# Two or three weight loads in flight instead of as many as the ring holds, at the end of the stream

## The chip, the cores and the metric

The kernel runs on all 8 cores of one Trainium2 chip. Each core computes its own 64 of the 512 positions and reads all weights for itself. The metric is the device time of the slowest core, in microseconds (us), as the median of several runs. The profile is one execution, and its page shows the slowest of its cores.

## What is computed

Two layers of a streaming encoder, in float32. Each layer is a token mixer (causal pooling and windowed attention, merged by gates) and a SwiGLU feed-forward network, and a final RMSNorm follows:

```python
def reference(x, ...):
    for l in range(DEPTH):                       # 2
        h = rmsnorm(x, norm_mix[l])
        proj = h @ w_in[l]
        ...
        a = multiscale_pool(u, pool_w[l], pool_scale[l]) @ w_branch_pool[l]
        q, k = rope(q, pos), rope(k, pos)
        b = swa_sink_attention(q, k, v, sinks[l]) @ w_branch_attn[l]
        gates = jax.nn.sigmoid(h @ w_gate[l] + b_gate[l])
        g_a, g_b = gates[..., :D_MODEL], gates[..., D_MODEL:]
        x = x + (g_a * a + g_b * b) @ w_out[l]
        h2 = rmsnorm(x, norm_ffn[l])
        x = x + (jax.nn.silu(h2 @ w_ffn_gate[l]) * (h2 @ w_ffn_up[l])) @ w_ffn_down[l]
    return rmsnorm(x, norm_final)
```

x is (1, 512, 1024), the hidden width of the feed-forward part is 2816. The weights of both layers come to about 114 MB, which every core reads once.

## The kernel before

**The stream.** All weights are laid out on the host as one stream of 111 loads (`CHUNKS`), in the order in which TensorE uses them. Most are 1 MB (128 partitions of 2048 floats), eight are 0.75 MB, two are half a MB: these are the last two, 109 and 110. Loads 0 to 53 belong to layer 0, the rest to layer 1. Loads 85 to 110, which the change touches, are the later part of layer 1: the strips of the gate and up matrices that are left (the 0.75 MB loads are 91 to 98), and from load 99 on the down projection.

**The ring.** A load goes to slot n % 12 of a ring of 12 slots in SBUF (`ring`, `SLOTS`). Each slot has a semaphore `landed`; a load raises it by 16, one for each DMA engine that has brought its part, and so a load is whole when all 16 have. Load n may be issued when the work on load n - 12 is done: in layer 0 VectorE counts it with `lo_ready`, in layer 1 TensorE counts it with `products`.

**The queues.** All loads of the stream are issued by SP, one after the other, in the loop at L298 to L309. Behind them SP issues the two loads of the final gain (`fgain`, L312) and, when VectorE is done, the two stores of the output (L316).

**Layer 1.** TensorE takes the loads in order (`take`): it waits for `landed` of the slot and does 8 matmuls of 64 output rows each (`folded`, L611) with a 1 MB load, 4 with a load of half a MB. Nothing else of size runs at the end. The down projection adds up in one PSUM bank over its 12 loads. When the last is in, VectorE adds the residual (L1339), ScalarE squares, VectorE sums, TensorE adds the halves (L964), the root is taken, and VectorE scales by `rstd` and `fgain` (L1351).

Of the kernel before, what the change touches and what calls it, by code (L numbers as in the profile page):

```python
# [45 lines left out]
SLOTS = 12  # L46
# [85 lines left out]
CHUNKS = weight_chunks()  # L132
# [6 lines left out]

PLAIN = [0, 1, 2, 3] + [n for n, (label, _) in enumerate(CHUNKS) if label in ((0, "ffn_gate", 0), (0, "ffn_up", 0))][0:2]  # L140
SPLIT = [n for n, (label, _) in enumerate(CHUNKS) if label[0] == 0 and n not in PLAIN]


def trunk(nc, x_main, x_extra, stream, consts, pool_w, gate_bias, final_gain, out):
    ctx = ExitStack()
    with ctx:
# [117 lines left out]
        def sem(name):  # L264
            return ctx.enter_context(nc.semaphore(name))

        landed = [sem(f"landed{i}") for i in range(SLOTS)]
# [27 lines left out]
        @block.sync  # L295
        def _(sp):
            sp.dma_start(x[:], x_main).then_inc(x_in, 16)
            for n, w in enumerate(WIDTHS):  # L298
                if n >= SLOTS:

                    if n - SLOTS in SPLIT:
                        sp.wait_ge(lo_ready, SPLIT.index(n - SLOTS) + 1)
                    else:
                        sp.wait_ge(products, n - SLOTS + 1)
                if n == SLOTS + 1:

                    sp.wait_ge(e_done, 1)
                sp.dma_start(ring[:, n % SLOTS, 0:w], stream[OFFSETS[n]:OFFSETS[n + 1]].rearrange(  # L308
                    "(p w) -> p w", w=w)).then_inc(landed[n % SLOTS], 16)  # L309
            for h in range(2):  # L310

                sp.dma_start(fgain[h * HALF:(h + 1) * HALF], final_gain[h:h + 1].to_broadcast([HALF, BANK])  # L312
                             ).then_inc(fgain_in, 16)
            for h, half in enumerate(HALVES):
                sp.wait_ge(S[1]["x_done"], h + 3)
                sp.dma_start(out[:, half], mix[:, half]).then_inc(out_sent, 16)  # L316
            sp.wait_ge(out_sent, 16 * 2)

        @block.scalar
        def _(act):  # L320
# [10 lines left out]
            def move(dst, src, scale=1.0):  # L331
                return nc.scalar.activation(dst, src, ACT.Copy, scale=scale)  # L332

            def split_hi(j):

                n = SPLIT[j]
                act.wait_ge(landed[n % SLOTS], 16 * (n // SLOTS + 1))
                if j >= HI_SLOTS:

                    act.wait_ge(products, SPLIT[j - HI_SLOTS] + 1)  # L340
                move(w_hi[:, j % HI_SLOTS, 0:WIDTHS[n]], ring[:, n % SLOTS, 0:WIDTHS[n]]).then_inc(hi_ready, 1)

            for l in range(DEPTH):
# [119 lines left out]
                if l == 0:  # L463
# [28 lines left out]
                    move_behind = {4 * i + 30: i for i in range(5)} | {48: 5}  # L492
                    for j in range(len(SPLIT)):
                        n = SPLIT[j]
                        split_hi(j)
# [938 lines left out]
```

## Time and profile before

| | us |
|---|---|
| median of 3 runs | 365.66 |
| lowest, highest | 364.44, 370.02 |
| span of the profiled execution, slowest core (1) | 363.1 |
| spans of all cores in it | 358.2 to 363.1 |

TensorE is busy in 90% of that span, VectorE in 44%, ScalarE in 39%, GpSimd in 9%. The stream takes 93.7% of what the 16 DMA engines have in time, and the core moves 116.07 MB at a mean of 320 GB/s.

The span runs from the first to the last instruction of a core. The time of a run lies 1.3 us (lowest) to 2.6 us (median) above this span. Shares of busy time are means over stages with different limits, so the end of the span has to be looked at by itself.

### The profile page before, as it was taken

What the parts mean: (1) busy time and instruction counts of PE and PEld (TensorE: products, weight loads), DVE (VectorE), ACT (ScalarE), POOL (GpSimd) and SP (SyncE); (2) the same over time, 40 slices, a digit from 0 to 9 for tenths busy, and PEclk for the clock granted to TensorE, in tenths of its full rate; (3) what the DMA queues carried; (4) which work ended last, traced back from release to release, by engine and by line L of the source; (5) the groups of instructions that cost most, each with busy time, mean ns of one, the idle gap of its engine ahead of it and who ended that gap; (6) DMA issues with size and microseconds to landing.
All of it is one profiled execution on the core that took longest, in us unless ns stands there. A gap on an engine that the chain in (4) does not pass through costs nothing.

```text
span 363.1 us, 3611 instructions; the slowest of 8 cores (358.2 to 363.1 us)
## 1 busy us (share of the span) xinstructions
PE 325.1 (90%) x1443; PEld 189.2 (52%) x1443; DVE 160.7 (44%) x164; ACT 142.6 (39%) x142; POOL 34.0 (9%) x45
## 2 busy tenths in 40 slices
PE   7696999988989899999999999999999978777764
PEld 7263377755764687777987765432233322221111
DVE  1325253994988589888988830131120000000002
ACT  3307465475565577777777341221022010102001
POOL 3422920151000000000000004000000000000000
PEclk9699998999999999999999999999988888888887
DMA  6999999999997999999999999999999999999970
GB/s 181 321 341 342 344 343 335 338 334 344 331 339 231 269 317 338 336 345 341 344 342 349 344 318 324 341 347 340 345 344 344 341 351 309 341 343 337 341 239 32
DMA packets 17240, 116.07 MB, mean 320 GB/s; under 512 B 2036, under 2 KB 2420, under 8 KB 4296
## 3 DMA queue, kind: packets, MB, share of 16 engines
q1 hardware_dynamic: 16576, 114.30, 93.7%
q10 hardware_dynamic: 520, 1.51, 1.5%
q8 instruction: 11, 0.18, 0.2%
q0 software_dynamic: 128, 0.03, 0.1%
q14 instruction: 5, 0.04, 0.0%
HBM read 115.57 MB, written 0.26 MB: 319 GB/s over the span
## 4 chain that ended last, share of the span: by engine, by line
PE 59%; DMA 24%; DVE 10%; issue 2%; ACT 2%; SPq 1%; POOL 1%; DVEq 0%; ACTq 0%
DMA ring<-stream 24%; PE psum L611 17%; PE psum L577 11%; PE psum L578 10%; PE psum L579 10%; DVE w_lo L1089 6%; PE psum L568 3%; PE psum L558 3%; ACT w_hi L332 2%; PE psum L669 1%; PE psum L672 1%; POOL probs L1052 1%; SPq L308 1%; PE psum L716 1%; PE psum L804 1%
## 5 line engine op out<-in xcount | busy, mean ns | idle before, releaser
L1089 DVE TENSOR_TENSOR w_lo<-ring,w_hi 128x2048 fp32r<-128x2048 f32 x48 | 109.8, 2296 | 40.1 <-PE psum L579 30.9
L332 ACT ACTIVATE w_hi<-ring 128x2048 fp32r<-128x2048 f32 x48 | 91.5, 1915 | 37.9 <-PE psum L579 33.2
L611 PE MATMUL psum<-ring,nT 128*64 128x512 f32 (+2 forms) x288 | 68.6, 617 | 7.1 <-DMA ring<-stream 6.9
L577 PE MATMUL psum<-w_hi,n_lo 128*128 128x512 f32 (+1 forms) x124 | 49.1, 396 | 4.9 <-DVE w_lo L1089 3.1
L578 PE MATMUL psum<-w_lo,n_hi 128*128 128x512 f32 (+1 forms) x124 | 47.8, 385 | 0.0
L579 PE MATMUL psum<-w_hi,n_hi 128*128 128x512 f32 (+1 forms) x124 | 47.6, 384 | 0.0
L611 PEld LDWEIGHTS psum<-ring,nT 128*64 128x64 f32 x288 | 21.3, 148 | 47.2 <-issue 45.6
L611 PE MATMUL psum<-ring,hT 128*64 128x512 f32 x88 | 25.4, 710 | 8.4 <-DMA ring<-stream 8.3
L577 PEld LDWEIGHTS psum<-w_hi,n_lo 128*128 128x128 f32 x124 | 23.6, 191 | 13.4 <-issue 5.8
L1261 DVE SCALAR_TENSOR_TENSOR gate<-psum,rstd,gate 128x512 f32<-128x512 f32 (+2 forms) x9 | 6.3, 703 | 53.4 <-PE psum L611 53.4
L600 PE MATMUL psum<-ring,nT 128*128 128x512 f32 (+1 forms) x56 | 23.9, 582 | 3.7 <-DMA ring<-stream 3.7
L579 PEld LDWEIGHTS psum<-w_hi,n_hi 128*128 128x128 f32 x124 | 23.7, 191 | 5.0
L578 PEld LDWEIGHTS psum<-w_lo,n_hi 128*128 128x128 f32 x124 | 23.8, 192 | 4.0
L454 ACT ACTIVATE gate<-psum,rstd 128x512 f32<-128x512 f32 (+2 forms) x9 | 5.8, 641 | 36.2 <-PE psum L611 36.2
L611 PEld LDWEIGHTS psum<-ring,hT 128*64 128x64 f32 x88 | 6.1, 153 | 26.6 <-DMA ring<-stream 18.7
L600 PEld LDWEIGHTS psum<-ring,nT 128*128 128x128 f32 x56 | 11.3, 207 | 13.7 <-issue 13.1
L577 PE MATMUL psum<-w_hi,h_lo 128*128 128x512 f32 x44 | 17.6, 401 | 0.0
L579 PE MATMUL psum<-w_hi,h_hi 128*128 128x512 f32 x44 | 17.2, 391 | 0.0
L578 PE MATMUL psum<-w_lo,h_hi 128*128 128x512 f32 x44 | 17.2, 391 | 0.0
L1007 POOL TENSOR_TENSOR turn_cos<-kv,con 128x128 f32<-128x128 f32 x2 | 2.6, 1296 | 150.9 <-ACT kv L332 150.9
L1339 DVE TENSOR_TENSOR xf<-psum,xf 128x256 f32<-128x256 f32 x2 | 0.8, 420 | 33.7 <-PE psum L611 33.7
L541 ACT ACTIVATE sq<-xf 128x256 f32<-128x256 f32 x2 | 0.7, 417 | 28.9 <-DVE xf L1339 28.9
(185 smaller groups left out, 329.7 us busy)
## 6 DMA issues: line engine op xcount, KB each, us to landing
ring<-stream SPq DMA_DIRECT2D x101, 1024.0 KB, 15.1
ring<-stream SPq DMA_DIRECT2D x8, 768.0 KB, 28.5
ring<-stream SPq DMA_DIRECT2D x2, 512.0 KB, 32.3
con<-consts ACTq DMA_DIRECT2D x1, 608.0 KB, 15.4
x<-x_main SPq DMA_DIRECT2D x1, 512.0 KB, 6.2
poolw<-pool_w ACTq DMA_DIRECT2D x1, 512.0 KB, 20.0
xe<-x_extra ACTq DMA_DIRECT2D x1, 256.0 KB, 10.6
fgain<-final_gain SPq DMA_DIRECT2D x2, 128.0 KB, 27.3
```

The source lines that it names most:

```text
L308: sp.dma_start(ring[:, n % SLOTS, 0:w], stream[OFFSETS[n]:OFFSETS[n + 1]].rearrange("(p w) -> p w", w=w)).then_inc(landed[n % SLOTS], 16)
L332: return nc.scalar.activation(dst, src, ACT.Copy, scale=scale)
L454: nc.scalar.activation(silu[:, i % 2, 0:w], psum[:, B_GU[i % 2][0], 0:w], ACT.Silu, scale=rstd[:]).then_inc(s["silu_done"], 1)
L558: return nc.tensor.transpose(psum[:, bank, n * width:(n + 1) * width], src, ident[0:width, 0:width])
L568: mm = nc.tensor.matmul(psum[:, bank, 0:width], lhs(k0 + i), w[:, i, :], start=start and i == 0, stop=stop and i == w.shape[1] - 1)
L577: nc.tensor.matmul(out, lhs_lo[:, k, :], hi, start=start, stop=False)
L578: nc.tensor.matmul(out, lhs_hi[:, k, :], lo, start=False, stop=False)
L579: return nc.tensor.matmul(out, lhs_hi[:, k, :], hi, start=False, stop=stop)
L600: mm = nc.tensor.matmul(dst, plain[:, k, :], chunk[:, at + i, :], start=first, stop=last)
L611: mm = nc.tensor.matmul(psum[h * HALF:(h + 1) * HALF, bank, 0:width], lhs(k), w[:, 2 * i + h, :], start=k == k_first, stop=k == k_last)
L1089: nc.vector.tensor_tensor(w_lo[:, j % LO_SLOTS, 0:WIDTHS[n]], ring[:, n % SLOTS, 0:WIDTHS[n]], w_hi[:, j % HI_SLOTS, 0:WIDTHS[n]].bitcast( ...
L1261: nc.vector.scalar_tensor_tensor(hid[:, i % 2, 0:w], psum[:, B_GU[i % 2][1], 0:w], rstd[:], silu[:, i % 2, 0:w], ALU.mult, ALU.mult).then_ ...
```

## The change

Loads 85 to 98 are issued only when the load three before them has landed, loads 99 to 110 only when the load two before them has. The wait is for the full count of 16 on the slot of that earlier load. The wait for a free slot stays, ahead of it. The order, sizes and places of the loads stay, and so does every other engine's program.

```diff
+IN_FLIGHT = {n: 3 if n < len(CHUNKS) - 12 else 2 for n in range(len(CHUNKS) - 26, len(CHUNKS))}
...
                 if n == SLOTS + 1:
 
                     sp.wait_ge(e_done, 1)
+                if n in IN_FLIGHT:
+                    before = n - IN_FLIGHT[n]
+                    sp.wait_ge(landed[before % SLOTS], 16 * (before // SLOTS + 1))
                 sp.dma_start(ring[:, n % SLOTS, 0:w], stream[OFFSETS[n]:OFFSETS[n + 1]].rearrange(
                     "(p w) -> p w", w=w)).then_inc(landed[n % SLOTS], 16)
```

## Rows read from the trace of the kernel before

**Rows 1.** The page, core 1: busy tenths of the DMA engines, GB/s, 40 slices

```profile
DMA  6999999999997999999999999999999999999970
GB/s 181 321 341 342 344 343 335 338 334 344 331 339 231 269 317 338 336 345 341 344 342 349 344 318 324 341 347 340 345 344 344 341 351 309 341 343 337 341 239 32
```

**Rows 2.** The view of the cores: span and mean granted clock of TensorE

```profile
core 1: 363.1 us, clock 0.932
core 2: 361.2 us, clock 0.968
```

**Rows 3.** The chain that ended last, core 1, from 300 us: start, us, what

```profile
290.00 62.61 DMA ring<-stream x2
...
352.65 4.46 PE psum L611 x16
...
360.00 0.48 DVE mix L1351
```

**Rows 4.** Timeline of core 1, matmuls: start, us, what [idle before <- its releaser]

```profile
329.98 2.33 PE L611 MATMUL psum<-ring,hT 128*64 128x512 f32 x8 [0.94 <-DMA ring<-stream]
...
348.29 2.33 PE L611 MATMUL psum<-ring,hT 128*64 128x512 f32 x8 [1.01 <-DMA ring<-stream]
```

**Rows 5.** Waits of SP's queue, core 1, 300 to 327 us: total, times, longest

```profile
SPq L308 <- PE psum L611: 19.8, 10, 4.6
```

**Rows 6.** Line L308, core 1, its last three loads, 108 to 110

```profile
L308 SPq DMA_DIRECT2D ring<-stream x3: 2542/2589/2595, 318.4 to 323.6; - x3
...
DMA to landing us min/median/max: 31.6/33.0/34.2
```

**Rows 7.** Stretches of core 1; at the end: TensorE's clock, DMA share, GB/s

```profile
343.00:350.00 7.00, 5.63 (x24) 1.26 (x19) 0.00 (x0) 0.00 (x0) 0.00 (x0) 0.81 0.97 335
350.00:357.00 7.00, 4.97 (x20) 1.21 (x16) 0.00 (x0) 0.00 (x0) 0.00 (x0) 0.81 0.24 71
```

**Rows 8.** Core 2: the same stretch, and its last two groups of matmuls

```profile
350.00:357.00 7.00, 4.35 (x19) 1.22 (x19) 1.51 (x4) 0.75 (x2) 0.00 (x0) 1.00 0.45 158
...
350.44 2.90 PE L611 MATMUL psum<-ring,hT 128*64 128x512 f32 x12 [1.21 <-DMA ring<-stream]
354.12 1.08 PE L611 MATMUL psum<-ring,hT 128*64 128x512 f32 x4 [0.79 <-DMA ring<-stream]
```

**Rows 9.** Line L308, core 1, three loads issued with two others in flight

```profile
L308 SPq DMA_DIRECT2D ring<-stream x3: 327/328/328, 99.7 to 107.1; - x3
...
DMA to landing us min/median/max: 8.2/9.0/9.8
```

**Rows 10.** Line L308, one load each: cores 1, 1, 7 and 6, nearly empty queue

```profile
L308 SPq DMA_DIRECT2D ring<-stream x1: 328/328/328, 114.1 to 114.1; - x1
...
DMA to landing us min/median/max: 5.9/5.9/5.9
...
L308 SPq DMA_DIRECT2D ring<-stream x1: 328/328/328, 118.0 to 118.0; - x1
...
DMA to landing us min/median/max: 6.8/6.8/6.8
...
L308 SPq DMA_DIRECT2D ring<-stream x1: 327/327/327, 112.8 to 112.8; - x1
...
DMA to landing us min/median/max: 6.1/6.1/6.1
...
L308 SPq DMA_DIRECT2D ring<-stream x1: 328/328/328, 116.3 to 116.3; - x1
...
DMA to landing us min/median/max: 6.6/6.6/6.6
```

**Rows 11.** The page's issues, core 1: count, KB each, median us to landing

```profile
fgain<-final_gain SPq DMA_DIRECT2D x2, 128.0 KB, 27.3
out<-mix SPq DMA_DIRECT2D x2, 128.0 KB, 1.8
```

## The prediction

> **What bounds the kernel now.** I read the page's slices first: the DMA engines are full in nearly every slice, and move 309 to 351 GB/s in the 24 slices ahead of the last two, where the figure falls to 239 and 32 [rows 1]. Then the view of the cores: the time is that of core 1, 363.1 us, and core 2 is 1.9 us behind it [rows 2]. Then the chain that ended last: from 290.0 to 352.6 us it is one piece of weight loads, then 4.46 us of matmuls, then the final norm [rows 3]. The timeline of TensorE shows how the chain looks inside: each group of eight matmuls (2.33 us) waits for its load; the first group of the rows starts at 329.98 and the seventh at 348.29, so a 1 MB load lands every 18.31 / 6 = 3.05 us [rows 4]. The queue of SP, whose waits I read next, waits only for matmuls that free a slot [rows 5]; by then 10 or 11 loads are in flight, since a load lands 31.6 to 34.2 us after its issue [rows 6], and 33 / 3.05 = 10.8. So the end is set by the rate of the stream and by when its last three loads (108 of 1 MB, 109 and 110 of half a MB) are whole.
>
> A load is whole when all 16 DMA engines have delivered their part. Load 108, issued at 318.4, lands at 352.6; load 110, issued at 323.6, at 355.2 [rows 6]. Yet the DMA engines of core 1 are only 24% busy from 350 to 357 us, at 71 GB/s, after 97% in the seven before [rows 7]: most have finished, and a few bring the rest. Those few finish their last MB in 355.2 - 352.6 = 2.6 us, faster than 3.05, once the others are quiet. The lag is therefore a share of a common supply, at least in part, and a supply can be shared otherwise.
>
> **The change, part by part.** No load, byte or matmul is removed or moved. Added are 26 waits on SP, ahead of loads 85 to 110. Fourteen of them (85 to 98) leave three loads in flight, twelve (99 to 110) leave two.
>
> *The wait instructions:* some tens of ns on a queue that already waits 19.8 us in 27 of its time [rows 5]: nothing. The older wait for a slot ends earlier than the new one in this stretch, so the new one takes its place. If a load were ready to flow only after such a wait and nothing else were in flight, each would cost all of its latency, 5.9 us [rows 10]; the cover is the one or two loads that still flow.
>
> *Three in flight, 14 loads:* from 99.7 to 107.1 us core 1 issued three loads with only two ahead of them, 0.1 to 0.9 us after the third last had landed: nearly what the change asks. They landed after 9.8, 9.0 and 8.2 us, the first at 109.5 and the last at 115.3 [rows 9], 2.9 us apart. Latency over three is 3.0 in the mean. With loads of 0.75 MB (91 to 98) the two ahead still last 4.6 us. Cost: nothing, bounds 0 and (9.8 / 3 - 3.05) x 14 = 3.1 us if the worst were the rule. I take 0.
>
> *Two in flight, 12 loads, eleven MB-lengths in all, since the last two are halves:* load n is issued when n-2 has landed, so two loads take one latency. The nearest rows are loads issued with one or none ahead, after the stall near 113 us: 5.9 and 6.8 us in core 1, 6.1 in core 7, 6.6 in core 6 [rows 10]. Half of each is 2.95, 3.4, 3.05 and 3.3; the mean is 3.18, against 3.05. I take the mean, as none of the rows is the steady state: 0.13 x 11 = 1.4 us lost. Bounds: half of 5.9 would gain 0.1 x 11 = 1.1; half of 6.8 costs 0.35 x 11 = 3.9. The reason that it might cost nothing: the first part of a latency lies beside the load ahead, and the engine that lags has that load still to finish. Only engines that are ahead fall idle.
>
> The Trainium skill, "DMA: Bandwidth & Descriptors", section "Anatomy of one DMA — SWDGE (gpsimd) path", fits a transfer as about 2.0 us plus its bytes at 436 GB/s. By that an estimate for 1 MB is 4.4 us, 2.2 for each of two in flight, and this part would cost nothing; the trace differs, with 5.9 to 6.8 us under shared load.
>
> *What the wait gives back:* it is for all 16 engines, so none can run further ahead than the loads in flight allow. If all ended together, the 71 GB/s x 7 us = 497 kB after 350 [rows 7] would take 497 / 344 = 1.4 us (344 kB/us being 1.049 MB in 3.05 us): until 351.4, not 355.2. Some spread stays. Core 2 shows how little it can be: 158 x 7 = 1106 kB after 350, 3.2 us, level end 353.2, last group of matmuls started at 354.1 [rows 8]: 0.9 us. With 0.9 left, core 1 has load 108 at 351.4 - 3.05 + 0.9 = 349.3 and load 110 at 352.3. TensorE's 16 matmuls need 4.4 us from 349.3: 353.7, not 357.1 [rows 3]. The tail after that (357.1 to 363.1) is untouched. Core 1 would end at 359.7. But core 2, whose spread is already small, gains nothing (with a spread of 0.4, 0.5 us) and ends at 361.2 [rows 2]: it becomes the slowest. So the gain is 1.9 us, bounds 0 (engines that lag for reasons of their own) and 2.4.
>
> *Queued behind the waits:* the two loads of the final gain, of 128 KB, now go out after load 110, when 108 has landed, near 350 us instead of 326. Today they land 27.3 us after issue, behind the queue; the two stores of equal size take 1.8 us [rows 11]. Even at 5.9 us plus 0.7 for the two issues they are there by 356.6, and the first use is at 360.0 [rows 3], which could move to 357: hidden. Without that cover every us late would be a us. The stores at the end wait for VectorE, as before.
>
> **Sum.** 363.1 - 1.9 + 1.4 = 362.6 us of span, 0.5 less. The median of the runs shown is 365.66, 2.6 above the profiled span; I keep that distance: 365.2 us.
>
> **The rivals.**
> *A. Levelled, a little lost (the forecast):* span 361.5 to 363.3. Chance 0.45.
> *B. No bubble at all:* the lagging engines are never idle and speed up as they did in the last MB. Span 361.2 at most and 360.7 at least, -1.9 to -2.4; with 1.1 us of gain from shorter queues, -3.5: 362.2 to 363.8 us. For it: the 2.6 us for the last MB. Against: half of three of the four latencies is not below 3.05. Chance 0.22.
> *C. The queue runs dry (the other side):* with two in flight the next load comes 6.6 us or more after the release, so every one lands 3.3 to 3.4 us after the other. Place: loads 99 to 110. Price: 0.25 to 0.35 x 11 = 2.8 to 3.9 us, less up to 1.9. It decides from 0.17 us a load on (1.9 / 11). Result +0.9 to +3.9: 366.6 to 369.6 us. For it: 6.6 and 6.8. Against: those came out of a stall of all cores, with every queue starting anew. Chance 0.23.
> The skill speaks for C in the same page's "Rules for kernel authors": issue a transfer early and wait late, since the fixed cost then overlaps. The trace agrees as to the direction (three in flight cost nothing, two are at the edge).
> *D. It does nothing:* the lagging engines have a rate of their own, the wait only stops the others, and whole loads land as before. 365.7 us. For it: the 3.05 us rate is that of the last engine, with queues full all the time. Against: again the last MB in 2.6 us. Chance 0.08.
> The same page says, in the section on the iDMA fabric, that a bulk load runs at the pace of its slowest engine; by that rule, D.
> What is left, 0.02, is anything large.
>
> **How the numbers follow.** Everything costed here lies within 4 us, and 2% is 7.3 us, about what a measurement of this kernel can tell from no change. So: within 2% 0.96, faster 0.02, slower 0.02. The range goes from B's lower end to most of C: 362.2 to 368.6; A's own is 364.1 to 365.9.
>
> **What would show it.** In the profile after: issue to landing near 9 us for loads 85 to 98 and 6 to 6.8 us for 99 to 110, instead of 31.6 to 34.2 as for the last three. SP's load instructions, 2.5 us long in the last three [rows 6], back to 0.33 as in [rows 9]. TensorE's groups of eight every 3.1 to 3.2 us after load 99; every 3.3 or more is C, 3.05 is B. In the seven us in which the last load lands, the DMA share of core 1 should fall from near full to nothing within 2 us; if it tapers over 5 us as now, the levelling failed. The slowest core should be one like core 2. The prediction is wrong if the span is under 360.7 or over 364.5, or if the last scaling waits for the gain's load.

## The result, and the profile after

| | before | after |
|---|---|---|
| median, us (6 runs each) | 365.07 | 369.81 |
| span of the profiled execution, slowest core | 363.1 | 366.9 (its time 369.05) |
| spans of the cores | 358.2 to 363.1 | 363.6 to 366.9 |

The changed kernel is slower: its ratio to the kernel before is 1.0137, 95% interval [1.0103, 1.0171], or 4.7 us between the medians; runs in the chip's slower state, in which the cores of one die take longer, are left out of the ratio. The forecast was 365.2 us, with a range up to 368.6. The slowest core of the profiled execution is now core 0.

The slices of the page, core 0, answer to [rows 1]:

```profile
DMA  7999999999996899999999999999999999898981
GB/s 213 319 348 337 347 342 347 342 337 329 317 314 230 252 314 339 335 336 349 347 348 338 340 333 309 336 345 349 339 340 352 345 340 307 282 339 285 305 290 41
```

From the 35th slice on the busy share and the rate are no longer level: 282, 339, 285, 305 GB/s where there were 341, 343, 337, 341, and 290 in the 39th. The engines, full in these slices before, now have gaps.

The chain that ended last, core 0 from 318 us (start, us, what), answers to [rows 3]:

```profile
318.66 0.02 SPq L314
...
318.70 7.17 DMA ring<-stream
...
325.94 7.64 DMA ring<-stream
...
333.64 6.85 DMA ring<-stream
...
340.55 6.67 DMA ring<-stream
...
347.29 6.59 DMA ring<-stream
...
353.94 5.53 DMA ring<-stream
...
359.51 1.10 PE psum L618 x4
```

That is the loss itself. The chain runs through SP's new wait: each link is a load that was issued when the load two before had landed, and its whole latency lies on the chain. From 318.66 to 353.88 us five links carry ten loads, 7.04 us for two, 3.52 us each, against 3.05 [rows 4]. The last link is load 110: issued at 353.94, when 108 is whole, landed 5.53 us later. Then TensorE takes 1.1 us, and the norm and the stores 6.3 us (6.0 before).

Line L315 (L308 before) shows what became of [rows 6]; these are ten loads of core 1:

```profile
L315 SPq DMA_DIRECT2D ring<-stream x10: 327/328/328, 312.4 to 343.2; - x10
...
DMA to landing us min/median/max: 6.7/7.0/7.3
```

The issues take 0.33 us again, and a load lands after 7 us instead of 31. The matmuls of core 1 (start, us, what, idle before) answer to [rows 4]:

```profile
326.62 1.94 PE L618 MATMUL psum<-ring,hT 128*64 128x512 f32 x8 [2.44 <-DMA ring<-stream]
329.07 1.94 PE L618 MATMUL psum<-ring,hT 128*64 128x512 f32 x8 [0.51 <-DMA ring<-stream]
333.50 1.94 PE L618 MATMUL psum<-ring,hT 128*64 128x512 f32 x8 [2.50 <-DMA ring<-stream]
335.92 1.94 PE L618 MATMUL psum<-ring,hT 128*64 128x512 f32 x8 [0.48 <-DMA ring<-stream]
340.73 1.94 PE L618 MATMUL psum<-ring,hT 128*64 128x512 f32 x8 [2.87 <-DMA ring<-stream]
```

The loads land in pairs, 2.4 us and then 4.4 to 4.8 us apart. The second of a pair was already queued and follows at once; the first found its queue empty on many engines. By the packet records 7 to 9 of core 1's 16 engines are at work between 327.3 and 328.8 us, behind the issue of a load at 326.6.

And the stretch 320 to 345 us of core 1, before and then after (the last three numbers are TensorE's clock, DMA share, GB/s):

```profile
320.00:345.00 25.00, 19.16 (x73) 4.82 (x69) 0.62 (x1) 1.98 (x3) 0.00 (x0) 0.81 1.00 344
```

```profile
320.00:345.00 25.00, 15.67 (x67) 4.01 (x65) 0.00 (x0) 1.98 (x3) 0.00 (x0) 1.00 0.86 291
```

In the mean of the 8 cores the share falls from 1.00 to 0.925 and the rate from 341.5 to 306.4 GB/s, 10.3%. So 7.5% is engines without work. The rest is slower packets, a packet being what one engine moves at a time: the mean packet of 8 KB takes 0.395 us instead of 0.384.

The trace records, for each load, when each of the 16 engines brought its part. From these, in the mean of the 8 cores (per MB: the time between two loads being whole, divided by the MB between them; lag: from the first to the last engine of a load):

```
                     loads 85-98   loads 99-108   108 to 110   lag 85-98   lag 99-108   mean span
                     us per MB     us per MB      us           us          us           us
before               3.16          3.14           3.22         3.3         3.5          360.6
changed kernel       3.08          3.50           5.25         2.0         1.4          365.1
changed again (e5)   3.10          3.56           4.82         1.9         1.5          365.4
```

The three stages add up: 12 MB x (3.08 - 3.16) = -1.0 us, 10 MB x (3.50 - 3.14) = +3.6 us, 5.25 - 3.22 = +2.0 us, together +4.6; the mean span grew by 4.5. These are single executions, and stages of the same form differ between them: where two whole loads were in flight (the changed kernel, e3, e4, e5) loads 99 to 108 took 3.50 to 3.64 us per MB.

### The profile page after: what moved, and what is told of

The parts are those of the page before. It is cut to its first block, busy times and chain, and to the rows that moved or that the text cites. A ratio compares the mean times of both kernels' runs of the same rounds, so it can differ in the third digit from the quotient of the medians.

```text
span 366.9 us, 3637 instructions; the slowest of 8 cores (363.6 to 366.9 us)
## 1 busy us (share of the span) xinstructions
PE 316.8 (86%) x1443; PEld 188.9 (51%) x1443; DVE 160.7 (44%) x164; ACT 142.7 (39%) x142; POOL 36.2 (10%) x45
## 4 chain that ended last, share of the span: by engine, by line
PE 50%; DMA 33%; DVE 10%; issue 3%; ACT 1%; POOL 1%; SPq 1%; DVEq 0%
DMA ring<-stream 33%; PE psum L584 11%; PE psum L585 10%; PE psum L586 10%; PE psum L618 8%; DVE w_lo L1096 5%; PE psum L575 3%; PE psum L565 2%; PE psum L676 1%; PE psum L679 1%; ACT w_hi L339 1%; POOL probs L1059 1%; PE psum L723 1%; SPq L315 1%; PE psum L773 1%
## 5 line engine op out<-in xcount | busy, mean ns | idle before, releaser
L618 PE MATMUL psum<-ring,nT 128*64 128x512 f32 (+2 forms) x288 | 60.7, 553 | 10.7 <-DMA ring<-stream 10.5
L585 PE MATMUL psum<-w_lo,n_hi 128*128 128x512 f32 (+1 forms) x124 | 48.6, 392 | 0.0
L618 PEld LDWEIGHTS psum<-ring,nT 128*64 128x64 f32 x288 | 19.7, 136 | 45.0 <-issue 41.4
L618 PE MATMUL psum<-ring,hT 128*64 128x512 f32 x88 | 23.0, 643 | 16.9 <-DMA ring<-stream 16.9
```

What stands on the lines that cost most here:

```text
L585: nc.tensor.matmul(out, lhs_hi[:, k, :], lo, start=False, stop=False)
L618: mm = nc.tensor.matmul(psum[h * HALF:(h + 1) * HALF, bank, 0:width], lhs(k), w[:, 2 * i + h, :], start=k == k_first, stop=k == k_last)
```

## The experiments

Theory after the result: two loads in flight are too few, since the queue runs dry while the next load is on its way, and the last two loads add one bare latency. The levelling works but pays little. Rivals were that any such wait costs, that both limits together do it, and that only the very end matters.

**e1: three in flight throughout.**

```diff
-IN_FLIGHT = {n: 3 if n < len(CHUNKS) - 12 else 2 for n in range(len(CHUNKS) - 26, len(CHUNKS))}
+IN_FLIGHT = {n: 3 for n in range(len(CHUNKS) - 26, len(CHUNKS))}
```

> Three in flight for all of loads 85 to 110, none held to two. Theory 'two run dry' (the first load of each pair lands late, 3.50 us per MB instead of 3.14, and load 110 starts only when 108 is whole): both losses go, about 5.6 us on a core's end, and the 1 us that loads 85 to 98 gained in the changed kernel (3.08 us per MB against 3.16) stays. Time 0 to 2 us below the kernel before, ratio 0.995 to 1.000. Rival 'any wait for landings costs' (the wait instruction or the shallow queue as such): slower than before by at least half of the change's loss, ratio 1.006 or more. In the rows: issue to landing near 8 to 9 us to the end, loads 99 to 108 at 3.1 us each.

Measured: ratio to the kernel before 0.9982 [0.9956, 1.0007]. In its trace loads 99 to 108 take 3.13 us per MB, and 110 lands 3.5 us after 108. Core 1, ten loads of the last stage (318.0 to 345.3 us), and the stretch 320 to 345 us:

```profile
L315 SPq DMA_DIRECT2D ring<-stream x10: 327/328/328, 318.0 to 345.3; - x10
...
DMA to landing us min/median/max: 8.2/9.1/10.8
```

```profile
320.00:345.00 25.00, 19.43 (x67) 5.14 (x67) 0.62 (x1) 1.98 (x3) 0.00 (x0) 0.77 1.00 337
```

The whole loss is gone with the step from two to three. A wait for landings costs nothing as such. What shows that three are enough is the pace, 3.13 us per MB as without any limit (3.14). The latency over the depth says nothing by itself: since each load goes out when the one three before has landed, 9.1 / 3 = 3.03 has to come near the pace, and 7.0 / 2 = 3.5 does so too in the changed kernel.

**e2: the limit of two alone.** `range(len(CHUNKS) - 12, len(CHUNKS))`, all at two; loads 85 to 98 free.

> Only loads 99 to 110 are held, at two in flight; loads 85 to 98 go as before the change. Theory 'two run dry': the loss is that of the changed kernel, with the 1 us of the other part missing: ratio to the kernel before 1.014 to 1.018. Rival 'the step from three to two': if the loss came from both limits together, this one loses clearly less, ratio under 1.008.

Measured: 1.0162 [1.0119, 1.0206], inside what the theory gave. The limit of three has no part in the loss.

**e3: the last two loads set free.** The range ends at `len(CHUNKS) - 2`.

> The changed kernel, but the last two loads, 109 and 110 of half a MB, go out without a wait for landings, right behind 108. In the changed kernel the time from the landing of 108 to that of 110 was 5.25 us in the mean of the cores, against 3.22 before. Theory: 110 is issued 3 us earlier and lands 2.5 to 3 us after 108; a core's end gains about 2 us over the changed kernel (0.5 less where TensorE, which needs 4 us from 108 on, is then the last), ratio to the kernel before 1.008 to 1.011. Rival 'only the rate of 99 to 108 matters': no change against the changed kernel, 1.013 or more.

Measured: 1.0139 [1.0096, 1.0182], where 1.008 to 1.011 was expected. By the time alone that is the rival's figure (1.013 or more). In the trace the step did what it should: 110 lands 3.56 us after 108, not 5.25, and from the landing of 108 to the end of the span 10.8 us pass in the mean of the cores, against 12.6 in the changed kernel, 12.3 in e5 and 10.6 before. But loads 99 to 108 took 3.64 us per MB in this execution, and the slowest core, 372.4 us, is 4 us behind the mean. The 1.7 us are shown in the last stage and not in the time of the slowest core.

**e4: two in flight for all 26 loads.**

> Two in flight for all of loads 85 to 110. Theory: 12 MB more at 3.50 us instead of 3.08 us per MB cost 5 us on top of the changed kernel's 4.7: time 9 to 11 us above the kernel before, ratio 1.025 to 1.030. The 0.75 MB loads (91 to 98) suffer more than in proportion, since a latency has a part that does not shrink with the size; 1.035 if that part is half of it. Rival 'loss only at the end' (loads 99 to 110 are special, the earlier ones are covered by TensorE's backlog): ratio under 1.018.

Measured: 1.0344 [1.0308, 1.0381]; the upper figure expected. Loads 85 to 98 now take 3.79 us per MB. Core 1, six loads of 0.75 MB (302.0 to 317.2 us):

```profile
L315 SPq DMA_DIRECT2D ring<-stream x6: 327/328/328, 302.0 to 317.2; - x6
...
DMA to landing us min/median/max: 5.3/5.7/5.9
```

All cores taken together it is 6.0 us for 0.75 MB and 6.9 us for 1 MB: a quarter less to move shortens the latency by 13%, so that two of the smaller loads cost more per MB. The loss is not a matter of the end of the kernel.

**e5: the changed kernel again,** as a yardstick on the chip of e6 to e8.

> The changed kernel itself once more, on the chip of the three runs that follow, as their yardstick. Expected ratio to the kernel before 1.012 to 1.018; in its rows 6.8 to 7.0 us from issue to landing for loads 99 to 108 and 3.5 us per MB.

Measured: 1.0139 [1.0096, 1.0181].

**e6: one at a time, loads 99 to 108.**

```diff
+IN_FLIGHT = {n: 3 if n < len(CHUNKS) - 12 else 1 for n in range(len(CHUNKS) - 26, len(CHUNKS) - 2)}
```

> Loads 99 to 108 one at a time; 85 to 98 at three as in the changed kernel, 109 and 110 without a wait for landings. It measures a load's latency with nothing ahead of it. Theory 'the queue runs dry while the next load is on its way': if 2.0 to 2.3 us of a load's time does not move bytes, a load alone takes 2.2 us plus 2.5 to 3.3 us, so 4.7 to 5.5 us, and loads 99 to 108 land that far apart: the span grows by 12 to 20 us over the changed kernel's. Rival 'the engines are slow after a pause' (the slow first packets cost more than the flight itself): 6 us or more per load, span +25 us or more. Half of this latency would say that two in flight need not lose (2.4 to 2.8 us per load); that they lose 3.5 would then come from the two loads not overlapping as they could.

Measured: 388.47 us in a single run; the slowest core's span is 386.5 us, 16.8 more than e5's 369.7, inside what the theory gave. Core 1, nine loads:

```profile
L315 SPq DMA_DIRECT2D ring<-stream x9: 327/328/328, 320.1 to 360.7; - x9
...
DMA to landing us min/median/max: 4.7/4.9/6.1
```

A load alone takes 4.9 us (5.1 in the mean of the cores). The packet records split it: 1.0 us from the issue to the first packet, then 16 first packets of 0.76 us in the mean, later ones of 0.31 to 0.32 us, eight packets for each engine. So 2.5 us move bytes (8 x 0.31) and 2.4 to 2.6 us do not. The Trainium skill, "DMA: Bandwidth & Descriptors", section "Anatomy of one DMA — SWDGE (gpsimd) path", fits about 2.0 us fixed plus the bytes at 436 GB/s for transfers that GpSimd issues, by which an estimate for 1 MB is 4.4 us; the trace, with loads issued by SP, lies half a us above. Half of 4.9 is 2.5 us, less than the 3.05 of the stream: by the latency of an empty queue two in flight would lose nothing. They do lose, since with a second load under way the latency is 7 us. Why it grows so far this run does not show, and the theory's words "the queue runs dry" don't explain it fully.

**e7: half steps, on 64 partitions.** Loads 99 to 108 as two transfers, each with a semaphore of its own, 2 MB in flight as before:

```diff
+                if n in HALVED:
+                    sp.dma_start(ring[0:64, n % SLOTS, 0:w], src[0:64]).then_inc(landed[n % SLOTS], 16)
+                    if n - 2 in HALVED:
+                        sp.wait_ge(landed_b[n % 2], 16 * ((n - HALVED[0]) // 2))
+                    sp.dma_start(ring[64:P, n % SLOTS, 0:w], src[64:P]).then_inc(landed_b[n % 2], 16)
+                    continue
```

> As the changed kernel, but loads 99 to 108 go out as two transfers of 64 partitions each with a semaphore of their own, each issued when the same half of the load two before has landed. In flight are 2 MB as before, released in steps of half a MB. Theory 'coarse steps': with two whole loads the release comes only when the slowest of 16 engines ends a whole MB, and the next MB starts late by the fixed part; with half steps three halves (1.5 MB, 4.6 us) are still queued when the next is issued instead of 1 MB (3.05 us), so the queue doesn't run dry: 3.1 to 3.2 us per MB, and the change's loss shrinks to the 2 us of the last two loads, ratio 1.004 to 1.010. Rival 'bytes in flight': 2 MB are too few however they are cut, 3.4 to 3.6 us per MB, ratio 1.012 or more.

Measured: 1.0511 [1.0434, 1.0588] and 5.04 us per MB, beyond both readings. Core 1, 320 to 345 us:

```profile
320.00:345.00 25.00, 13.03 (x39) 3.65 (x41) 0.00 (x0) 1.98 (x3) 0.00 (x0) 0.79 1.02 220
```

The engines are never idle and yet move 220 GB/s: their 8 KB packets take 0.60 us instead of 0.38. Transfers to 64 partitions run at under two thirds of the rate. The Trainium skill, same page, "Rules for kernel authors", asks for 128 partitions for maximum bandwidth; the trace agrees, with 220 against 344 GB/s. As a test of the step size the run is worthless.

**e8: four in flight for all 26 loads.**

> Four in flight for all of loads 85 to 110. Theory: like three in flight it costs nothing, since three ahead last 9 us; the lag of the slowest engine is held to about two loads instead of one. Ratio to the kernel before 0.995 to 1.001, 3.05 to 3.15 us per MB, issue to landing near 12 us. If the gain came from levelling alone it would be a little less than with three in flight (0.998).

Measured: 0.9986 [0.9957, 1.0016]. 3.13 us per MB in the last stage, lag 2.7 us.

**e9, e10: half steps on all partitions, half the columns each** (`ring[:, n % SLOTS, 0:w // 2]` from `src[:, 0:w // 2]`, and the other half). In e10 the last two loads are free as well.

> The half steps once more without what spoiled the run on 64 partitions (there every 8 KB packet took 0.6 us instead of 0.31, with the engines full). Loads 99 to 108 go out as two transfers of all 128 partitions and half the columns (4 KB rows), each issued when the same half of the load two before has landed; 2 MB in flight as in the changed kernel. Theory 'coarse steps let the queue run dry': 3.1 to 3.25 us per MB in place of 3.5, the 1.6 to 2 us of the last two loads stay, ratio to the kernel before 1.004 to 1.009. Rival 'bytes in flight': 3.4 to 3.6 us per MB, ratio 1.012 or more.

> The same half steps, and loads 109 and 110 without a wait for landings. Both losses of the changed kernel are then gone by the theory: ratio 0.997 to 1.003, 110 lands 3.2 to 3.6 us after 108. Rival 'bytes in flight': 1.008 or more.

Measured: 1.0123 [1.005, 1.0196] and 1.0143 [1.0059, 1.0227], at 3.69 and 3.65 us per MB. Against the theory of coarse steps, but each half reads 4 KB out of every 8 KB, so the read pattern could be at fault. Setting the last loads free again does not show in the time, while in the trace 110 lands 3.3 us after 108 instead of 4.8, and the end comes 10.8 us after 108 instead of 12.3.

**e13: the same half steps, each half in one piece.** The host lays out each chunk of loads 99 to 108 as two blocks:

```diff
+        if len(parts) in HALVED:
+            chunk = np.concatenate([chunk[:, 0:SLOT // 2].reshape(-1), chunk[:, SLOT // 2:].reshape(-1)])
         parts.append(chunk.reshape(-1))
```

> Half steps for loads 99 to 108 as in e9, 2 MB in flight, but the host lays each half out on its own in the stream, so a half reads half a MB in one piece (in e9 it read 4 KB out of every 8). In e9 the engines of core 1 were full (0.99) and still moved 309 GB/s, in the rows as slow packets. Reading 'e9 lost by its own access pattern': here 3.1 to 3.3 us per MB, ratio 1.004 to 1.009 (the last two loads still cost 1.6 to 2 us), and coarse steps are the cause after all. Reading 'too few bytes in flight': still 3.45 us per MB or more, ratio 1.010 or more, so the size of a step is not the cause.

**e14: its control, 3 MB in flight in half steps.** The same, with `IN_FLIGHT` of e1 and three semaphores in place of two.

> The control for e13: the same split transfers and layout, with 3 MB in flight in half steps, and three in flight for the last two loads too. If splitting as such costs nothing: as three whole loads in flight, 3.1 to 3.2 us per MB, ratio 0.996 to 1.001. If the split transfers are slower by themselves: 3.3 us per MB or more, ratio above 1.004, and e9, e10 and e13 say nothing about the depth.

Measured: e13 1.0111 [1.0072, 1.0149], 3.42 us per MB; e14 1.0024 [0.9994, 1.0054], 3.16 us per MB. The stretch 320 to 345 us of core 1, e13 and then e14:

```profile
320.00:345.00 25.00, 16.10 (x63) 4.79 (x61) 0.00 (x0) 1.98 (x3) 0.00 (x0) 0.93 0.97 297
```

```profile
320.00:345.00 25.00, 15.97 (x67) 4.89 (x67) 0.43 (x1) 1.98 (x3) 0.00 (x0) 1.00 1.01 346
```

The control's pace shows that split transfers are not slow by themselves; its ratio is a little above what was expected, but not clear of 1. So e13 speaks: with finer steps the engines are hardly idle any more (0.97 here, 0.975 in the mean of the cores, against 0.925), and still the stream runs at 305.6 GB/s, where the changed kernel had 306.4. The packets have become slower instead: they are of 4 KB here and take 0.208 us in the mean, 0.416 for 8 KB, against 0.193 in e14. The pace of 3.42 us lies between what the two readings gave (3.1 to 3.3, and 3.45 or more), the ratio in the second. So the coarse step is not the main cause; at most it has a part, as 3.42 is below the 3.50 to 3.64 of whole loads. With 2 MB in flight the core got 287 to 306 GB/s in the means of these executions, cut or whole; whether that shows as empty queues or as slow packets depends on the cut. With 3 MB it got 338 to 343. How much of e9's loss came from its read pattern stays open: its pace is 0.55 us per MB above that of the kernel before, e13's 0.28, while the ratios, 1.0123 and 1.0111, don't differ.

**e11, e12, e15: versions that might beat both.** e11 is e1 with the last two loads free. e12 holds three in flight from load 63 on, 48 loads instead of 26: `range(DONE[1, 'gate', 0], len(CHUNKS))`. e15 is e12 once more.

> Three in flight for loads 85 to 108, loads 109 and 110 without a wait for landings. Tried as a version that may beat both. Three in flight throughout came to 0.998 with an interval that holds 1. Expected 0.996 to 1.000: a few tenths of a us from the last two loads at most.

> Three in flight from load 63 on (48 loads instead of 26), so the lag of the slowest engine never grows. If 3.08 to 3.12 us per MB against 3.16 in loads 85 to 98 came from the shorter queue, 20 more loads gain up to 1 us more: ratio 0.994 to 0.998. If it came only from paying back a lag that had grown, there is nothing more to gain: 0.998 to 1.000.

> The kernel of e12 a second time, three in flight from load 63 on, since its interval [0.9928, 0.9996] only just left out 1. If the gain is real: 0.994 to 0.999 again. If it was chance: an interval that holds 1 well inside, centre 0.998 to 1.001.

Measured: e11 0.9972 [0.9933, 1.0011], e12 0.9962 [0.9928, 0.9996], e15 0.9989 [0.9954, 1.0024]. The gain of e12 is not confirmed by its repeat. The five measurements with three or four whole loads in flight (e1, e8, e11, e12, e15) lie between 0.996 and 0.999: if levelling gives something, it is 0.4 to 1.4 us, and only one of the five intervals leaves out 1. None of them is shown to beat the kernel before.

## Why the prediction was wrong

The forecast was a span 0.5 us shorter; the mean span grew by 4.5 us. Of the 5 us between them, 2.3 come from the ten loads 99 to 108 (1.3 forecast, 3.6 measured), 1.9 from the last two (0.1 and 2.0), and 0.9 from the gain (1.9 forecast, 1.0 measured in loads 85 to 98). By its own signs the outcome is C: the loads come every 3.5 us after load 99, and the span, 366.9 us, is over 364.5.

**What bounds the kernel.** Right. The stream's rate and the landing of the last loads set the end. A change of the rate went into the time in full: 4.6 us in the stages, 4.5 in the spans.

**The wait instructions.** Right: 0.33 us per issue, and e1 shows that the waits as such are free.

**Three in flight at no cost.** Right. The pace was 3.08 us per MB in place of 3.16, which is 1.0 us over 12 MB; but in the other runs with three in flight there it was 3.06 to 3.14, and in e2, where these loads were free, 3.14 in the mean of cores 4 to 7, so a gain of this size is not shown. Issue to landing was 9.1 us in the mean for the 1 MB loads there, the 9 us named.

**Two in flight, 3.18 us per MB.** This is the step that failed: the term of 1.4 us measured 3.6 on loads 99 to 108 alone. I took the mean of four latencies, 5.9, 6.1, 6.6 and 6.8 us [rows 10]. In the steady state with one whole load ahead it is 6.9 us in the mean of the cores, 7.0 on the chain. The four rows had one load ahead too, but one that landed 1.2 us (for 5.9), 2.4 (6.1), 3.2 (6.6) and 2.1 us (6.8) later, where in the changed kernel it lands 3.3 us later in the mean. The same stall has seven loads with a single load ahead that landed 2.1 us later or more: they took 6.1 to 7.4 us, 6.6 in the mean, which would have given 3.3 us a load and 2.7 us of loss. And core 6 has one issued with 3.2 us of work ahead, in two loads, that took 7.1:

```profile
L308 SPq DMA_DIRECT2D ring<-stream x1: 328/328/328, 112.4 to 112.4; - x1
...
DMA to landing us min/median/max: 7.1/7.1/7.1
```

So the four rows had less ahead than the change leaves, and all came from a stretch in which core 1 moved 231 and 269 GB/s [rows 1], not 340. How much each of the two did is not shown. The pace that I set them against was low as well: 3.05 us is that of six steps, and over loads 99 to 108 core 1 had 3.18 before the change, all cores 3.14. The reason given for a low price, that only engines that are ahead fall idle, was wrong as well: 7.5% of all engine time was idle, and it was not made up elsewhere, since an engine that is busy in this stage is no faster than before (0.395 us a packet, 0.384 before).

**The last two loads.** A term that I mis-sized by its form. I counted 109 and 110 as one MB-length at 0.13 us. In truth the wait of 110 for the whole of 108 puts a bare latency behind 108, 5.25 us in the mean (4.8 in e5) in place of 3.2: 2.0 us (1.6). I had weighed TensorE's 4.4 us behind 108 as the longer of the two, and it no longer is. Two landings after each other were the thing to write down here, not a rate.

**What the wait gives back, 1.9 us.** One half of the mechanism is right: the lag of the last engine fell from 3.5 to 1.4 us. That the end comes forward by it is not shown. With the cost taken away, in e1, what remains is 0.7 us with an interval that holds zero. The kernel before brought core 1's last MB in 2.6 us, and in e1 it takes 3.4 us there: part of what levelling saves is lost again. Also, the slowest core need not be the one with the largest lag: in the profiled execution before, that was core 0 (5.6 us), and it ended 2.0 us ahead of core 1.

**The final gain's loads.** Right, on core 0: issued at 354.3 and 354.9, landed 3.8 to 5.1 us later, first used at 363.8.

**The rivals.** C came nearest, the queue that runs dry with 3.3 to 3.4 us per load; it had 0.23 and an upper end of 369.6 us, and the loads came slower still, every 3.5 us. That its figure for the time, 369.6, is so near the measured 369.81 is in part luck: it had no term for the last two loads. Its deciding point of 0.17 us a load was set against a gain of 1.9 us that wasn't there. B and D are out, B since the loss is there, D since the lag did shrink. The sentence of the Trainium skill that went with C ("DMA: Bandwidth & Descriptors", "Rules for kernel authors": issue early, wait late) agrees with the outcome at a depth of two; at three (e1) the trace shows no cost.

What stays open: why 2 MB in flight get at most 306 GB/s when a load alone lands in 5 us. Half of 5 is less than 3.05, so latency and pace alone would allow the full rate. That all cores burst and pause, and slow each other in the bursts, would fit the slower packets, but it is a guess, as no run here has fewer cores loading. Releasing a load on the landing of the first engine instead of the last was not tried.

## What to carry to other kernels

To bound loads in flight, lower the depth until the pace of the stream leaves that of the unlimited one: here it is 3.13 us per MB at four and at three, 3.5 at two and 5.2 at one. Issue to landing divided by the depth comes near the pace at any depth, so a latency prices a depth only if it was taken in the state that the change will leave: with the same work ahead, and with the stream as full as there. Rows from a stall, 5.9 to 6.8 us, were not it; the steady state took 7. At the end of a stream, write the last landings down one after the other, since a wait there adds a whole latency and no later load spreads it.

## What the runs showed of the hardware that I had not expected

- With 8 cores loading, a core got 338 to 343 GB/s with 3 MB or more in flight, 287 to 306 with 2 MB and about 200 with 1 MB (e6, 183 to 210 over the cores). Cutting 2 MB finer turned idle engines into slow packets and left the rate at 306 at best (e13).
- Transfers to 64 partitions keep all 16 engines busy at 220 GB/s, 0.60 us per packet of 8 KB.
- With one load in flight (e6) the 16 first packets of a load took 0.76 us each, later ones 0.31 to 0.32.
- With a deep queue the last of 16 engines lagged 5.6 us behind the first on one core and 1.4 us on another (loads 99 to 108 of the kernel before); this cost nothing that levelling could win back measurably.
